# Raw weight chunks placed by a written table, and twelve sums moved between two stages

### What is the reference?

```python
def finish_layer(h, mixed, gt1, sh2, sc2, gt2, w_out, ln1_g, ln1_b, w_ff1, w_ff2, ln2_g, ln2_b):
    y = mixed @ w_out                                   # 2048 x 2048
    h = layer_norm(ALPHA * h + gt1 * y, ln1_g, ln1_b)
    u = modulate(h, sh2, sc2)
    ff = jnp.square(jax.nn.relu(u @ w_ff1)) @ w_ff2     # 2048 x 8192, 8192 x 2048
    return layer_norm(ALPHA * h + gt2 * ff, ln2_g, ln2_b)

m = adaln(c, w_ada[l], b_ada[l])                        # silu(c) @ w_ada + b: sh1, sc1, gt1, sh2, sc2, gt2
qd, kd, vd, qh, zf, zb, ih, gh = split_projection(modulate(h, sh1, sc1) @ w_in[l])
...
o_da = da_output(diff_attend(qd, keys, vals, lam), da_norm_w[l], lam_init, h.dtype)
...
o_hg = hg_output(o_f + flip(o_b), gh, hg_norm_w[l], h.dtype)
h_new = finish_layer(h, jnp.concatenate([o_da, o_hg], axis=-1), gt1, sh2, sc2, gt2, ...)
```

### What does the change do?

`ADA_STEPS` gives the number of late sums in each step of the first value round, and `ADA_OWN` the own-chunk slots of heads 2 to 7 that hold one each. Twelve sums go from the latter to the former: steps 3 and 4 have two sums instead of one, steps 5 to 14 three instead of two, step 15 still two. The third sum of a step stands directly behind the second.

Raw chunks from the output projection on no longer go round the ring. A table, computed when the kernel is built, gives each chunk a place: the 29 of before, two more in `ybuf` (filled after step 19 of the value rounds), three in the map space, three in the space of the heads' own data, and, for feed-forward chunks, six that come free later (`gate`, two in `mix`, two in `ybuf` again, `xo`). The three of the map space and the three of the own data are used once.

```diff
-ADA_OWN = (2, 3, 4, 5)
+ADA_OWN = (3, 5)
-ADA_STEPS = {m: 2 if m > 4 else 1 for m in range(3, KT)}
+ADA_STEPS = {m: 3 if 5 <= m < KT - 1 else 2 for m in range(3, KT)}
...
+BASES = 29
+AHEAD_BASES = BASES - RAW_A
+ONE_SHOT_OUT = 3
+ONE_SHOT_FF = 3
+ROW_ENDS = 9
...
+def _rooms():
+
+    room, last = {}, {}
+    for i in range(OUT_AHEAD):
+        room[OUT0 + i] = f"ybuf{i}"
+    for i in range(AHEAD_BASES):
+        room[OUT0 + OUT_AHEAD + i] = i
+    for i in range(ONE_SHOT_OUT):
+        room[FF0 - ONE_SHOT_OUT + i] = f"map{i}"
+    for i in range(ONE_SHOT_FF):
+        room[FF0 + i] = f"own{i}"
+    for i in range(RAW_A):
+        room[FF0 + ONE_SHOT_FF + i] = AHEAD_BASES + i
+    assert len(room) == FF0 - OUT0 + ONE_SHOT_FF + RAW_A
+    free = [(n + RING_B * (n in WHOLE_CHUNKS), n, r) for n, r in room.items() if r in range(BASES)]
+    free += [(OUT0 + 14, None, "gate"), (FF0 - 0.5, None, "mix0"), (FF0 - 0.4, None, "mix1")]
+    free += [(FF0 - 0.3, None, "ybuf0"), (FF0 - 0.2, None, "ybuf1"), (FF0 - 0.1, None, "xo")]
+    for n in range(FF0 + ONE_SHOT_FF + RAW_A, N_CHUNKS):
+        choice = min((f for f in free if n < N_CHUNKS - ROW_ENDS or f[2] not in ("ybuf0", "ybuf1")), key=lambda f: f[0])
+        free.remove(choice)
+        last[n], room[n] = choice[1], choice[2]
+        free.append((n, n, choice[2]))
+    return room, last
...
+                if m == DA_STEP + 2:
+
+                    sp.wait_ge(S["o_full"], 1)
+                    for i in range(OUT_AHEAD):
+                        load(OUT0 + i)
...
-                    load(OUT0 + i)
+                    load(OUT0 + OUT_AHEAD + i)
...
-            for n in range(OUT0 + IN_VALUES, N_CHUNKS):
-                if n < OUT0 + RAW_B:
-                    sp.wait_ge(S["lo_ready"], OUT0 - RAW_A + n - OUT0 - IN_VALUES + 1)
-                elif n - RAW_B in WHOLE_CHUNKS:
-                    sp.wait_ge(S["chunk_used"], n - RAW_B + 1)
+            sp.wait_ge(S["y_full"], VALUES)
+            for n in range(OUT0 + OUT_AHEAD + AHEAD_BASES, FF0 + ONE_SHOT_FF):
+                load(n)
+            for i in range(RAW_A):
+                sp.wait_ge(S["lo_ready"], OUT0 - RAW_A + i + 1)
+                load(FF0 + ONE_SHOT_FF + i)
+            for n in range(FF0 + ONE_SHOT_FF + RAW_A, N_CHUNKS):
+                former = FORMER[n]
+                if former is None and ROOM[n] == "gate":
+                    sp.wait_ge(S["scaled"], 2)
+                elif former is None and ROOM[n] in ("mix0", "mix1"):
+                    sp.wait_ge(S["chunk_used"], FF0)
+                elif former is None and ROOM[n] in ("ybuf0", "ybuf1"):
+                    sp.wait_ge(S["y_turned"], 2)
+                elif former is None:
+                    sp.wait_ge(S["h_summed"], 2)
+                elif former in WHOLE_CHUNKS:
+                    sp.wait_ge(S["chunk_used"], former + 1)
                 else:
-                    sp.wait_ge(S["lo_ready"], split_before(n - RAW_B) + 1)
+                    sp.wait_ge(S["lo_ready"], split_before(former) + 1)
                 load(n)
...
                 gathered_low(m)
-                if ADA_STEPS.get(m) == 2:
+                for _ in range(ADA_STEPS.get(m, 1) - 1):
                     ada_sum()
```

More of the change, by code:

```diff
@@ L182, in split_before @@
     return n - sum(w < n for w in WHOLE_CHUNKS)
+def _rooms():
[20 more added lines that the diff above has]
+    return room, last
+ROOM, FORMER = _rooms()
 def build(nc, xc, xown, small, const, masks, wada_early, wada_late, wsmall, wown, wstream, out):
@@ L342, in build @@
     RAW_B = len(rawb)
+    assert RAW_B == BASES and IN_VALUES == AHEAD_BASES
+    rooms = {i: rawb[i] for i in range(BASES)}
+    for name, place in [(f"map{i}", hg_place + 4 * CW * i) for i in range(3)] + [
+            ("own0", own_place + 8 * CW), ("own1", own_place), ("own2", own_place + 4 * CW),
+            ("ybuf0", da_place), ("ybuf1", da_place + 4 * CW), ("mix0", x_place), ("mix1", x_place + 4 * CW),
+            ("gate", x_place + 8 * CW), ("xo", diag_place + 4 * (D // 2))]:
+        rooms[name] = nc.alloc_sbuf_tensor_at(f"raw_{name}", [P, CW], f32, offset=place)
     def rawb_step(i):
@@ L399, in build @@
     raw_loaded = [nc.alloc_semaphore(f"raw_loaded{i}") for i in range(RAW_A + IN_PLACE)]
-    rawb_loaded = [nc.alloc_semaphore(f"rawb_loaded{i}") for i in range(RAW_B)]
+    room_loaded = {r: nc.alloc_semaphore(f"room_loaded_{r}") for r in rooms}
     main_free = [S["main_free0"], S["main_free1"]]
@@ L416, in raw_of @@
             return raw[m % RAW_A], raw_loaded[m % RAW_A], 16 * (m // RAW_A + 1)
-        slot = (n - OUT0) % RAW_B
-        return rawb[slot], rawb_loaded[slot], 16 * ((n - OUT0) // RAW_B + 1)
+        return rooms[ROOM[n]], room_loaded[ROOM[n]], 16 * sum(ROOM[m] == ROOM[n] for m in range(OUT0, n + 1))
     def ring_at(n):
@@ L1253, in values_taken @@
                 act.wait_ge(S["chunk_used"], V0 + KT * (n + 1))
+                if n == 1:
+                    act.wait_ge(S["lo_ready"], split_before(OUT0 + OUT_AHEAD - 1) + 1)
                 for half in range(2):
@@ L1913, in expanded @@
                 over_features(hacc[:, t, :], sums[:, :] if i else rstd[:, :]).then_inc(S["h_summed"], 1)
+            dve.drain()
             projected(0)
```

### Where does the old version spend its time?

How to read it: one execution, slowest core, us unless ns; L and a number is a source line. 1 busy time by engine, 2 the same in 40 slices (tenths; PEclk the granted TensorE clock), 3 DMA queues, 4 the chain that set the end, 5 groups by cost and what they waited for, 6 DMA issues and landing times.

```text
span 1276.4 us, 15286 instructions; the slowest of 8 cores (1264.9 to 1276.4 us)
## 1 busy us (share of the span) xinstructions
PE 1116.1 (87%) x5424; PEld 849.0 (67%) x5424; DVE 999.8 (78%) x1367; ACT 680.7 (53%) x882; POOL 73.8 (6%) x66
## 2 busy tenths in 40 slices
PE   4676898999999999999899999995798988888784
PEld 1222587888888888888777788754566655555453
DVE  4787656887878888885879856588899999787776
ACT  3776544343443534333555443464687877676763
POOL 0323300000000000000034000001000000000000
PEclk9889799999999999999999999897898999898997
DMA  8999655877687776863246677788899999999992
GB/s 280 309 322 335 212 178 194 249 231 258 226 279 243 251 261 231 278 212 104 65 151 192 196 273 222 276 282 296 289 330 335 326 332 334 329 327 335 335 328 82
DMA packets 87195, 328.32 MB, mean 257 GB/s; under 512 B 9936, under 2 KB 10576, under 8 KB 83024
## 3 DMA queue, kind: packets, MB, share of 16 engines
q1 hardware_dynamic: 84528, 320.53, 76.8%
q10 hardware_dynamic: 2592, 6.82, 1.6%
HBM read 326.78 MB, written 0.52 MB: 256 GB/s over the span
## 4 chain that ended last, share of the span: by engine, by line
PE 32%; DVE 29%; DMA 23%; issue 7%; ACT 5%; DVEq 2%; POOL 1%; ACTq 0%; SPq 0%; POOLq 0%
DVE w L1384 16%; PE acc L759 13%; DMA rawb<-wstream 9%; PE sc L903 6%; DMA raw<-wstream 6%; DMA adab<-wada_late 4%; DVE adab L1714 4%; ACT w L1062 4%; PE acc L964 3%; DMA xst<-xc 2%; PE acc L921 2%; PE qb L779 1%; DVE g L1568 1%; PE tb L744 1%; PE sc L850 1%
## 5 line engine op out<-in xcount | busy, mean ns | idle before, releaser
L759 PE MATMUL acc<-x,w 128*128 128x512 f32 (+1 forms) x1920 | 370.9, 351 | 2.0 <-DVE w L1384 2.0
L1384 DVE TENSOR_TENSOR w<-rawb,w 128x1024 fp32r<-128x1024 f32 x264 | 315.2, 1243 | 49.2 <-ACT w L1062 48.1
L759 PEld LDWEIGHTS acc<-x,w 128*128 128x128 f32 x1920 | 308.6, 189 | 49.7 <-issue 2.3
L1062 ACT ACTIVATE w<-rawb 128x1024 fp32r<-128x1024 f32 x264 | 267.0, 1051 | 56.2 <-DMA rawb<-wstream 37.7
L1062 ACT ACTIVATE w<-raw 128x1024 fp32r<-128x1024 f32 (+1 forms) x142 | 147.9, 1048 | 165.3 <-DMA raw<-wstream 95.8
L1384 DVE TENSOR_TENSOR w<-raw,w 128x1024 fp32r<-128x1024 f32 (+1 forms) x142 | 171.2, 1215 | 75.4 <-ACT w L1062 74.6
L964 PE MATMUL acc<-w,fhl 128*128 128x512 f32 x512 | 148.1, 436 | 25.9 <-DVE w L1384 22.0
L1714 DVE CUSTOM_DVE_ANT_0 adab<-adab,silrow 128x1024 f32<-128x1024 f32 x128 | 156.0, 1220 | 14.3 <-DMA adab<-wada_late 13.4
L1026 PE MATMUL sc<-w,uhl 128*128 128x512 f32 x512 | 148.5, 431 | 19.3 <-DVE w L1384 10.5
L964 PEld LDWEIGHTS acc<-w,fhl 128*128 128x128 f32 x512 | 100.1, 207 | 66.1 <-ACT w L1062 28.5
L1026 PEld LDWEIGHTS sc<-w,uhl 128*128 128x128 f32 x512 | 97.8, 205 | 69.3 <-issue 37.0
(11 more groups left out here) (228 smaller groups left out, 1104.0 us busy)
## 6 DMA issues: line engine op xcount, KB each, us to landing
rawb<-wstream SPq DMA_DIRECT2D x270, 512.0 KB, 18.5
adab<-wada_late SPq DMA_DIRECT2D x128, 512.0 KB, 4.7
raw<-wstream SPq DMA_DIRECT2D x97, 512.0 KB, 5.1
adar<-wada_early SPq DMA_DIRECT2D x32, 1024.0 KB, 10.3
raw<-wown SPq DMA_DIRECT2D x41, 512.0 KB, 5.2
xst<-xc ACTq DMA_DIRECT2D x16, 384.0 KB, 9.6
raw<-wsmall SPq DMA_DIRECT2D x4, 384.0 KB, 15.4
adar<-wsmall SPq DMA_DIRECT2D x4, 384.0 KB, 9.2
```

The costliest lines, as they stand in the source:

```text
L759: ins = pe.matmul(bank[:, lo:hi], w2[slot_of(n)][:, w, kk * P:(kk + 1) * P], token_tiles(CK * j + kk, x)[:, lo // P:hi // P, :, :], start= ...
L1062: act.activation(whi(slot)[:, 0:width(n)], buf[:, 0:width(n)], ACT.Copy).then_inc(S["hi_ready"], 1)
L1384: tt(wlo(slot)[:, 0:w], raw_of(n)[0][:, 0:w], w2[slot].bitcast(f32)[:, 0, 0:w], ALU.subtract).then_inc(S["lo_ready"], 1)
```

### How long did it take before?

| | before |
|---|---|
| median of 3 runs (lowest, highest) | 1281.12 us (1280.07, 1355.87) |
| profiled execution: its time | 1278.17 us |
| profiled execution: span of the slowest core | 1276.4 us |
| PE / DVE / ACT busy, share of the span | 87% / 78% / 53% |
| HBM read | 326.78 MB, 256 GB/s over the span |
| chain that ended last: PE / DVE / DMA | 32% / 29% / 23% |

### What did the forecast say?

The prediction took the first value round as bound by a nearly full VectorE, the late feed-forward part by loads. It summed 1281 + 32 - 3 - 9.4 to about 1300 us and took 1298 us, between 1272 and 1309.

### What happened to the run time?

The other three are 1300.7, 1300.7 and 1317.5 us, so this first measurement is a wide one. The change makes the kernel 1.7% slower, about 21 us.

A forecast was written before the change was run, and what follows sets the result against it.

The forecast's parts named there:

- The wait: First value round: the third sum needs the buffer the first has just left, so VectorE waits some 2.9 us more.
- The work: First value round: the third sum adds 1.2 us of VectorE work, making 4.1 us in all with the wait.
- What idle time swallows: First value round: of the 4.1 us of wait and work, about 1.3 us was idle time of VectorE before.
- The size of the round: First value round: 2.8 us in seven steps, 3.7 us in three fuller ones, 1 us for steps 3 and 4: +32 us.
- The heads: Heads: TensorE is busy 40.00 of 40.00 us, so they give back at most 5 us, say 3.
- The places: Late feed-forward part, bound by loads: six more chunks ahead at 1.57 us each end loads and kernel 9.4 us earlier.
- The rival: First value round hides the third sum through TensorE slack; heads give 5 us, loads 9: 1267 us; no separate chance given.

### Why was the prediction right?

The forecast was a time of 1298 us from three terms (first value round +32 us, heads -3, feed-forward part -9.4), 1.3% above the time before. The measured time is 1.7% above it, and the main cause is the one that was named: in the first value round each step now has three sums of late modulations on two buffers, so the third waits for a load that can only be issued once the first is done. That wait is the larger part of the loss: with a third buffer, and the same sums and bytes, the round fell from 155.6 to 135.7 us, and the kernel from 1303.2 us (the changed kernel measured again) to 1280.1 us.

- **The wait.** Forecast from one row of before: a sum started 4.58 us after its load was issued, and with what stands between the first and the third sum VectorE would stand idle 2.9 us in each of ten steps. This holds. On core 2 after, the third sum started 4.14 to 5.25 us after the issue of its load, 4.59 in the mean, and VectorE stood idle between the two sums for 28.4 us in the ten steps, 2.8 us each: 24.7 for the load, and 3.7 for a result of ScalarE's that the subtraction between them needs. The Trainium skill's page "DMA: Bandwidth & Descriptors" says in its section "Rules for kernel authors" to issue a load early, compute, and wait for it late; the trace agrees, as the same load issued a step ahead left a wait of 0.0 us on this core. Taking the wait away shortened the round by only 19.9 us: 25.6 us of VectorE's idle time went, but it was busy 5.8 us longer with the same operations, as some of them now ran beside GpSimd's (the last section has the rows).
- **The work.** A sum of 1.2 us. With the third sum cut to 64 of its 1024 columns VectorE's busy time in the round fell by 9.4 us and the round by 9.0 us. TensorE's transposes wait for VectorE's copies, so what is taken from VectorE there shortens the round.
- **What idle time swallows.** The forecast let some 12 us of the wait and the work disappear in idle time that VectorE had before (18.6 us in the round). On core 2 its idle time before a split or a copy, for ScalarE or TensorE, fell from 15.7 to 8.1 us in the round, 7.6 us less. Another part came in a way that the prediction did not name: VectorE was busy only 10.1 us longer (105.3 to 115.4 us), where the eleven more sums that fell inside the round took 13.6 us. Other operations of it had become shorter (those on `gkt` from 658 to 410 ns each). The two make about 11 us, so this step was right in size, and its reason covers some two thirds of it.
- **The size of the round.** Forecast +32 us, measured +31.7 (123.9 to 155.6 us): 20.6 us more idle time of VectorE and 11.0 us more busy time. That it agrees to a third of a microsecond is luck, as the 32 us rest on a rough count (seven steps at 2.8 us, three at 3.7 us), and core 2 alone measured +30.0.
- **The heads.** Forecast -3 us, since TensorE is full there. The last projection came 3.3 us earlier in the median of the cores (602.6 to 599.3 us), and 2.2 us earlier when the changed kernel was measured again: twelve sums off an engine that isn't the bottleneck are worth little.
- **The places.** Forecast -9.4 us: six more chunks ahead at 1.57 us each, in a part bound by loads (at the 330 GB/s of its row a chunk takes 1.59 us, which would give 9.5). With the places alone, the sums put back, the feed-forward part fell from 345.6 to 336.6 us, -9.0, and the kernel took 1271.0 us, 0.9913 of before. The idle share of the DMA engines, added up from 740 to 1220 us, fell from 24.6 to 18.5 us on core 2 and from 29.8 to 18.6 us on core 4. Only 2.6 and 3.2 us of that lie in the gap from 880 to 900 us on which the prediction rests; the rest lies in other gaps, most of them before it. Nor does the kernel end as much earlier as the loads in every case: beside the moved sums the places took the time from 1308.9 to 1303.2 us, 5.7 us, which is of the size of the intervals.
- **What was left out.** The forecast put the stages between the first value round and the feed-forward part at nothing. They took 3.4 us longer in the median of the cores (152.4 to 155.8 us; 3.3 when measured again), 2.0 us of it with the places alone and 0.8 with the moved sums alone. Which operations they come from was not tested. The three terms as measured (+31.7, -3.3, -9.0) come to +19.4 us, as forecast (+19.6); with these 3.4 they come to +22.8, and by the ratio of 1.0173 the measured loss is 22 us. The forecast of 1298 us, 1.3%, was moreover taken 2 us below the 1300 us of its own sum.
- **The rival**, that slack in TensorE would hide the third sum (1267 us), doesn't hold: TensorE was busy 31.0 of 40 us in the changed round against 37.3 before on the same core, and it waited for VectorE's copies.

The change thus had a good half and a bad half. The good half alone takes 1271.0 us.

### What carries over to other kernels?

Here the longest burst of uses, and not their mean rate, decided how many buffers a stream of loads needed: two buffers served two sums a step at a wait of 0.3 to 1.3 us in the whole stage, by core, and a third sum in the same burst waited 2.5 us each time, at a DMA share of only 0.6. Before work is moved to a stage with idle time, look at who waits for that engine there and at the time from issue to landing, and give the moved use its own buffer or spread the uses. And take the halves of a change apart: here one gained 11 us alone and hid in the loss of the other.

### What did the runs show of the hardware?

With a buffer of its own for the third sum, some sums took much longer than the 1.22 us that a sum took before. In the timeline of that run on core 2, such a sum runs while GpSimd is at work:

```profile
657.79 1.09 POOL L757 TENSOR_TENSOR gks<-gks,lfo 128x256 f32<-128x256 f32 x1 [5.76 <-ACT gex L1252]
...
658.09 1.87 DVE L1786 CUSTOM_DVE_ANT_0 adab<-adab,silrow 128x1024 f32<-128x1024 f32 x1
...
659.02 1.41 POOL L760 TENSOR_TENSOR lfo<-lfo 128x256 f32<-128x256 f32 x1
...
660.39 2.10 POOL L757 TENSOR_TENSOR gks<-gks,lfo 128x256 f32<-128x256 f32 x1
```

The sum took 1.87 us, and GpSimd's operation on `gks` took 2.10 us beside other operations of VectorE, where the same operation took 0.65 us in the changed kernel, at 695.64 us, while VectorE waited. The Trainium skill's page "SBUF — State Buffer" says, in its section "SBUF: two separate sides", that VectorE and GpSimd take turns at one shared port pair when VectorE's operation has two inputs in SBUF, which this one has (`adab` and `silrow`), and GpSimd's reads SBUF, as this one does; the trace agrees with it. The groups of VectorE's operations from 640 to 712 us on core 2, changed kernel and then third buffer (busy us, mean ns of one, idle time before), show what it costs:

```profile
L1775 DVE CUSTOM_DVE_ANT_0 adab<-adab,silrow 128x1024 f32<-128x1024 f32 x18 | 22.1, 1230 | 14.6 <-DMA adab<-wada_late 14.4
L1680 DVE TENSOR_TENSOR gkt<-ko,gex 128x256 f32<-128x256 f32 x10 | 3.7, 410 | 0.0
```

```profile
L1786 DVE CUSTOM_DVE_ANT_0 adab<-adab,silrow 128x1024 f32<-128x1024 f32 x21 | 27.8, 1350 | 0.2
L1691 DVE TENSOR_TENSOR gkt<-ko,gex 128x256 f32<-128x256 f32 x12 | 8.1, 710 | 0.0
L1721 DVE CAST xs<-tb 64x512 fp32r<-64x512 f32 x8 | 5.5, 685 | 3.0 <-PE tb L814 2.8
```

A sum took 1350 instead of 1230 ns in the mean and an operation on `gkt` 710 instead of 410, while the copy `xs<-tb`, which has one input and not in SBUF, took the same (685 and 684). In the changed kernel GpSimd ran while VectorE waited for its load; with the wait gone the two meet, and 5.8 us of the 25.6 us of idle time came back as longer operations. The kernel before shows it too: there the operation on `gkt` took 658 ns.

The granted clock fell with the waits: in the windows from 640 to 760 us the granted clock of TensorE on core 2 was 0.93, 0.94 and 0.91 in the changed kernel, where TensorE was busy 29 to 31 of 40 us, and 1.00 before, at 37 to 40. With the third buffer, at 33 to 38 us, it was 0.96, 0.96 and 1.00. These lines end with the granted clock, the DMA share and GB/s; core 2 of before, then of after:

```profile
640.00:680.00 40.00, 36.81 (x242) 30.75 (x241) 33.34 (x55) 21.29 (x44) 20.31 (x18) 1.00 0.58 178
```

```profile
640.00:680.00 40.00, 29.15 (x168) 23.91 (x167) 28.99 (x49) 16.50 (x34) 12.74 (x12) 0.93 0.55 170
```

How much of the 20 us is due to the clock was not measured by itself.
